# A mixture-of-experts stage: the second expert of each pair fills its slots from the top down

**Trace summary.** The page is one execution under the profiler, slowest core; times in us unless marked ns, Lnnn a source line. Parts: engine busy times, 40 slices in busy tenths (PEclk is TensorE's granted clock), DMA queues, the critical chain, the costliest instruction groups (busy, mean ns, idle before and its releaser), DMA issues. The chain is left out here.

```text
span 1452.2 us, 21884 instructions
## 1 busy us (share of the span) xinstructions
PE 1385.5 (95%) x8426; PEld 954.0 (66%) x8426; DVE 712.9 (49%) x1259; ACT 392.1 (27%) x802; POOL 428.6 (30%) x321
## 2 busy tenths in 40 slices
PE   7999999999999989999999999999999989997886
PEld 5865556886454448877888878888877874332222
DVE  5262562124539987779543333551355463332225
ACT  3323564103343234332120022330354020000002
POOL 3411020720004617565373725133201013221110
PEclk9999999999999999999999999999999999999989
DMA  8225220122111213322514220232224868999996
GB/s 328 81 97 232 91 113 30 60 86 116 58 59 61 85 59 118 127 109 79 226 58 178 87 116 24 93 77 101 102 63 166 316 253 336 418 419 420 422 412 237
DMA packets 48438, 236.57 MB, mean 163 GB/s; under 512 B 12135, under 2 KB 13423, under 8 KB 27600
## 3 DMA queue, kind: packets, MB, share of 16 engines
q1 hardware_dynamic: 42720, 224.54, 39.8%
q0 software_dynamic: 5040, 8.27, 1.6%
q10 hardware_dynamic: 576, 2.36, 0.4%
HBM read 223.72 MB, written 21.51 MB: 169 GB/s over the span
## 5 line engine op out<-in xcount | busy, mean ns | idle before, releaser
L926 PE MATMUL psv<-arena 128*128 128x256 f32 x1648 | 361.1, 379 | 0.0
L926 PEld LDWEIGHTS psv<-arena 128*128 128x128 f32 x1648 | 313.0, 190 | 43.3 <-issue 1.0
L2694 DVE TENSOR_TENSOR arena<-arena,psv 128x512 f32<-128x512 f32 (+1 forms) x99 | 68.6, 693 | 275.1 <-PE psv L926 272.9
L888 PE MATMUL psv<-arena,wslot 128*128 128x512 f32 x384 | 170.7, 598 | 0.0
L1579 PE MATMUL pss<-arena 128*64 128x512 f32 x432 | 121.8, 634 | 15.6 <-DMA arena<-w_expert_in 14.9
L888 PEld LDWEIGHTS psv<-arena,wslot 128*128 128x128 f32 x384 | 71.2, 190 | 83.2 <-issue 82.9
L888 PE MATMUL pss<-arena 128*128 128x512 f32 (+1 forms) x256 | 106.1, 567 | 1.0 <-ACT arena L2057 1.0
L2926 DVE SCALAR_TENSOR_TENSOR arena<-psv,ccols,arena 128x510 f32<-128x510 f32 (+1 forms) x96 | 71.9, 749 | 50.0 <-ACT arena L2113 46.7
L926 PE MATMUL psv<-arena,wslot 128*128 128x256 f32 x384 | 86.3, 380 | 2.3 <-DVE arena L2694 1.3
L1579 PEld LDWEIGHTS pss<-arena 128*64 128x64 f32 x432 | 38.1, 145 | 70.7 <-issue 70.6
L1922 ACT ACTIVATE arena<-pss 128x512 f32<-128x512 f32 (+2 forms) x89 | 51.5, 579 | 112.8 <-PE pss L888 55.3
(11 more groups left out here) (425 smaller groups left out, 2070.5 us busy)
## 6 DMA issues: line engine op xcount, KB each, us to landing
wslot<-w_blocks SPq DMA_DIRECT2D x56, 1024.0 KB, 5.1
arena<-w_blocks SPq DMA_DIRECT2D x30, 1024.0 KB, 5.6
arena<-w_expert_out SPq DMA_DIRECT2D x29, 1024.0 KB, 25.2
arena<-w_expert_in SPq DMA_DIRECT2D x28, 1024.0 KB, 26.3
arena<-w_expert_in SPq DMA_DIRECT2D x28, 512.0 KB, 7.7
arena<-w_expert_in SPq DMA_DIRECT2D x6, 2048.0 KB, 24.6
y_dram<-arow SPq DMA_DIRECT2D x1, 4096.0 KB
arena<-c_pool SPq DMA_DIRECT2D x4, 1024.0 KB, 9.3
```

The costliest lines, as they stand in the source:

```text
L888: m = mm(o, l, r, start=(n == 0), stop=(n == len(pairs) - 1))
L926: m = mm(o[:, j * HALF_T:(j + 1) * HALF_T], l[:, c, j * P:(j + 1) * P], r[:, c, :], start=new and j == 0 and c == 0, stop=j == 1 and c == ...
L2694: L.did(V.tensor_tensor(o, x, y, ALU.add), *sig)
```

**Old kernel.**

- time, median of 3 runs: 1451.22 us (1451.13 to 1451.55)
- span of the profiled execution: 1452.2 us
- PE busy: 1385.5 us, 95%
- DVE busy: 712.9 us, 49%
- ACT busy: 392.1 us, 27%
- POOL busy: 428.6 us, 30%
- DMA: 236.57 MB, mean 163 GB/s
- packets of DMA under 512 B: 12135 of 48438

**Reference program.**

```python
def hier_moe(h, w_rg, w_re, w_e_in, w_e_out):
    t = h.reshape(-1, D)
    pg = jax.nn.softmax((t @ w_rg).astype(jnp.float32), axis=-1)
    gp, gi = lax.top_k(pg, 1)
    le = (t @ w_re).astype(jnp.float32).reshape(-1, N_GROUPS, EXPERTS_PER_GROUP)
    le = jnp.take_along_axis(le, gi[:, :, None], axis=1)[:, 0]
    ew, ei = lax.top_k(jax.nn.softmax(le, axis=-1), TOP_K_INNER)
    ew = ew / jnp.sum(ew, axis=-1, keepdims=True)
    weights = gp * ew
    eid = gi * EXPERTS_PER_GROUP + ei
    gates = jnp.einsum('tk,tke->et', weights, jax.nn.one_hot(eid, N_EXPERTS, dtype=jnp.float32))

    def body(acc, inp):
        wi, wo, ge = inp
        a, u = jnp.split(t @ wi, 2, axis=-1)
        return acc + ((jax.nn.silu(a) * u) @ wo) * ge[:, None], None

    y, _ = lax.scan(body, jnp.zeros(t.shape, jnp.float32), (w_e_in, w_e_out, gates))
```

**Patch.** Expert 1 of each pair now puts its first token in slot 63 and goes downwards. For that there is a second slot matrix beside each of the two: `rplaced_up` and `rkept_up`, written by the same comparison through a view with its last axis reversed. TensorE takes the reversed one for the upper half; in the first of the two products, all matmuls of expert 0 now come ahead of those of expert 1. The mask product on GpSimd is made for each expert by itself, reversed for the second.

```diff
--- before.py
+++ after.py
@@ -558,6 +558,8 @@
             return wout[2 * (n % RING) + x][:, c, :]
 
         rkept = at(14 * K, NT, 2, CAP)
+        rkept_up = at(12 * K, NT, 2, CAP)
+        rplaced_up = at(10 * K, 2 * NT, CAP)
         mask_t = at(14 * K, NT, P)
         mask = arow.rearrange("p a n -> p (a n)").rearrange("p (t x n) -> p t x n", t=NT, x=2)
         last_wt = picked.rearrange("p t n -> p (t n)")[:, 0:4 * NT].rearrange("p (t k x) -> p t k x", t=NT, k=2)
@@ -1547,12 +1549,12 @@
             hold("v", 2)
 
             o = bank("v")
-            L.need(s["first_ready"])
-            for t in range(NT):
-                for k in range(2):
-                    slots = rtok[:, t, k, :].rearrange("p (i x) -> p i x", x=2)
-                    for x in range(2):
-                        m = mm(o[x * CAP:(x + 1) * CAP, 0:NP], rplaced[:, 2 * t + k, :], slots[:, :, x],
+            for x in range(2):
+                L.need(s["first_ready"])
+                for t in range(NT):
+                    for k in range(2):
+                        slots = rtok[:, t, k, :].rearrange("p (i x) -> p i x", x=2)
+                        m = mm(o[x * CAP:(x + 1) * CAP, 0:NP], (rplaced, rplaced_up)[x][:, 2 * t + k, :], slots[:, :, x],
                                start=(t == 0 and k == 0), stop=(t == NT - 1 and k == 1))
             m.then_inc(s["full_v"], 1)
 
@@ -1562,7 +1564,7 @@
                 for k in range(2):
                     slots = tok_at[:, t, k, :, :].rearrange("p r (i x) -> p (r i) x", x=2)
                     for x in range(2):
-                        m = mm(o[x * CAP:(x + 1) * CAP, 0:ROUNDS * NP], rkept[:, t, k, :], slots[:, :, x],
+                        m = mm(o[x * CAP:(x + 1) * CAP, 0:ROUNDS * NP], (rkept, rkept_up)[x][:, t, k, :], slots[:, :, x],
                                start=(t == 0 and k == 0), stop=(t == NT - 1 and k == 1))
             m.then_inc(s["full_s"], 1)
 
@@ -2636,10 +2638,14 @@
 
                 return last_wt[:, :, k, x:x + n].unsqueeze(3).broadcast_to([P, NT, n, CAP])
 
-            L.did(TT(mask, rkept[:, :, 0, :].unsqueeze(2).broadcast_to([P, NT, 2, CAP]), per_slot_of(0, 0, 2), ALU.mult))
+            up = slice(None, None, -1)
             for x in range(2):
-                part = rkept[:, :, 0, :]
-                L.did(TT(part, rkept[:, :, 1, :], per_slot_of(1, x, 1)[:, :, 0, :], ALU.mult))
+                n = up if x else slice(None)
+                L.did(TT(mask[:, :, x, n], rkept[:, :, 0, :], per_slot_of(0, x, 1)[:, :, 0, :], ALU.mult))
+            for x in range(2):
+                n = up if x else slice(None)
+                part = rkept[:, :, 0, n]
+                L.did(TT(part, rkept[:, :, 1, n], per_slot_of(1, x, 1)[:, :, 0, :], ALU.mult))
                 L.did(TT(mask[:, :, x, :], mask[:, :, x, :], part, ALU.add), s["table_ready"] if x else None)
             last = last_of(pool)
 
@@ -3350,7 +3356,8 @@
             rnd, slf = tround.rearrange("p t k -> p (t k)"), slot_f.rearrange("p t k -> p (t k)")
             L.did(V.tensor_reduce(slot_f, rplace, AXX, ALU.add))
             places = over(const[:, C_IOTA:C_IOTA + CAP], 2 * NT)
-            L.did(V.tensor_tensor(rplaced, along(slf, CAP), places, ALU.is_equal), s["first_ready"])
+            for held_at in (rplaced, rplaced_up[:, :, ::-1]):
+                L.did(V.tensor_tensor(held_at, along(slf, CAP), places, ALU.is_equal), s["first_ready"])
 
             L.did(V.tensor_reduce(tmax[:, 2:3], b[:, NT * NE:(NT + 1) * NE], AXX, ALU.max), s["free_v"])
             scale(rthr, iota[:, 1:ROUNDS], float(CAP))
@@ -3381,7 +3388,8 @@
             L.did(V.tensor_reduce(tmax[:, 3:4], tmax[:, 8:8 + ROUNDS], AXX, ALU.add))
             L.did(V.tensor_scalar(turns_u[:, 1:2], tmax[:, 3:4], float(HALF), -1.0, ALU.mult, ALU.add))
             L.did(V.tensor_copy(turns_u[:, 0:1], tmax[:, 3:4]), s["turns_ready"])
-            L.did(V.tensor_tensor(rkept.rearrange("p t k n -> p (t k) n"), along(fst, CAP), places, ALU.is_equal))
+            for held_at in (rkept, rkept_up[:, :, :, ::-1]):
+                L.did(V.tensor_tensor(held_at.rearrange("p t k n -> p (t k) n"), along(fst, CAP), places, ALU.is_equal))
             for t in range(NT):
                 mul(tok_at[:, t], rtok[:, t].unsqueeze(2).broadcast_to([P, 2, ROUNDS, NE]),
                     rround[:, 2 * t:2 * t + 2, :].unsqueeze(3).broadcast_to([P, 2, ROUNDS, NE]), s["table_ready"])
```

**Effect.** New time over old: 1.0014, so close to no change.

| | before | after |
|---|---|---|
| time, median of 20 runs each | 1451.87 us | 1453.69 us |
| ratio after to before | | 1.0014 (1.0008 to 1.0020) |
| span of the profiled execution | 1452.2 us | 1451.9 us |

What follows compares the result with a forecast made beforehand. VectorE's back-to-back work before the expert loop, then the saturated weight stream, were taken as the bound; two added comparisons, 2 x 0.69 = 1.4 us, move the end to 1452.6 us, 8 times in 10 between 1447.5 and 1455.5.

Steps and rivals of the forecast that it cites:

- The price: Between routing and expert loop: a second comparison on VectorE, made twice, costs about 0.7 us each, 1.4 us in all.
- the way to the other side: Software queue: reversal evens the DMA load, takes some 5 us off the most loaded engine, end at 1447.8; faster 0.30.
- The link through TensorE's queue: Before the expert loop: table product takes 3.68 us, first pair's transposes directly behind it, so that pair starts 1.4 us later.
- What restarts the stream: Input to the expert loop: first pair frees the weight buffers; DMA 0.63 busy from 1200 to 1210, full at 419 GB/s afterwards.
- the sum of the forecast: Whole kernel: the end moves by 2 x 0.69 = 1.4 us, to 1452.6 us.
- Nothing absorbs it: From first pair to kernel end: the DMA stream is full afterwards, so the whole 1.4 us delay reaches the end.
- The reordered product: First product on TensorE: separate groups per expert lose their overlap, but stay inside the time VectorE is busy.
- The places of the rows: Gathers and scatters: where filled rows lie could outweigh the delay; merely other, no faster engines leave 1.4 us, slower ones add.

**Why the prediction was right: two comparisons on the path that the weight stream waits for.**

The main cause of the slowdown is the second one-hot comparison, made twice on VectorE between routing and the expert loop. Added alone to the kernel before, into matrices that nobody reads, the two made it slower by 1.7 us, ratio 1.0012 (1.0003 to 1.0021); the whole change made it slower by 2.0 us, ratio 1.0014 (1.0008 to 1.0020).

- The price. Each added comparison was put at 0.7 us, 1.4 in all. The pair takes 1.42 us where one took 0.69, and the first transposes of the expert loop start 11.95 us after the first comparison instead of 10.50: 1.45 us. The forecast of 1452.6 us was 1.4 above the 1451.22 of the first three runs. By 20 runs on each side the kernel before is at 1451.87 and the changed one at 1453.69, inside the forecast range. The slowdown of 2.0 us has an interval of 1.2 to 2.9 us, so it fits the 1.4 and doesn't prove them. The sum for the way to the other side was off by a little: 1452.6 less a fifth of 23 us is 1448.0, not 1447.8.
- The link through TensorE's queue. The forecast said that the table product (TensorE's second product, which multiplies the token numbers by the matrix of all rounds) stands directly ahead of the transposes of the first pair. With one comparison made six times behind the first gather's list, the gather started at the same distance as in the changed kernel, and the transposes came 3.62 us later, right after the table product. The time was 5.7 us above the kernel before (ratio 1.0039, 1.0025 to 1.0052; 4.9 us by the medians), against 5.0 by the same sum.
- What restarts the stream. The forecast said that the first pair frees the weight buffers. That is only half of it. The DMA moved 424 GB/s in the 2 us from 1190 us, and 25 GB/s from 1200 to 1202 us in the kernel before, 0 in the changed one. What ended this gap was a load of output weights that doesn't wait for the pair: the sync queue holds it until ScalarE has copied the result of the table product. It started 10.90 us after the first comparison before, and 12.34 us in the changed kernel. The refills of the input weights do wait for the pair; the first came 1.20 us late and not 1.45, because the first transposes took 1.32 us instead of 1.97, at a granted clock of 0.82 instead of 0.50. Both hang on the table product, so the sum of the forecast stays.
- Nothing absorbs it. By the times this fits: 1.7 us (0.4 to 3.0) where the two comparisons alone had moved the first pair by 1.44 us, and 5.7 us (3.6 to 7.5) where seven, one in front of the index list and six behind it, had moved it by 5.07. The traces back it less evenly. In the 200 us from the first comparison the sync queue moved 72.59 MB in the kernel before, 71.88 with the two comparisons alone and 70.81 with the comparison made six times; at the 419 GB/s of the full stream that is 1.7 and 4.2 us of stream missing. In the changed kernel it moved 72.41 MB, and 72.48 in a second trace, so only 0.4 and 0.3 us are missing, and with its instructions but plain slots 71.96 MB, 1.5 us. Why the two traces with reversed slots lost less stream stays open; the times don't follow it.
- The reordered product. The forecast held it to be hidden behind VectorE. It grew from 1.11 to 2.07 us and ended at 1192.13; VectorE came to its result at 1192.47, without waiting. This was close: 0.34 us were left. With this order and the split mask work alone the kernel was at ratio 1.0006 (0.9997 to 1.0015) and the transposes 10.43 us after the comparison. The mask product grew from 1.05 to 1.32 us, with 3 us of idle time behind the mask work.
- The places of the rows. The strongest way to the other side, 5 us won by an evener load of the DMA engines, did not come. With all the change's instructions and plain slots the kernel was at 1.0017 (1.0008 to 1.0026); with the slots reversed, at 1.0014 and again at 1.0012 (1.0003 to 1.0021). By these ratios the places are worth 0.4 to 0.7 us, less than the intervals resolve; the medians of the kernels with plain and with reversed slots, run beside one another, are 1453.88 and 1453.85 us. In the full stream the DMA moved 419 GB/s both in the kernel before and in the changed one. The Trainium skill, "DMA: Bandwidth & Descriptors", section "The descriptor swizzle", says that a transfer of 1 MiB to 128 partitions gives partitions 0 to 63 to engines 0 to 7 and partitions 64 to 127 to engines 8 to 15, four neighbouring partitions at a time. If the gathers and scatters followed that rule, the reversal would only swap loads among the upper eight and even nothing out. The times, equal within their intervals, agree with it; no run here shows single engines.

What stays open: with the reversed slots and the copies made on ScalarE, the kernel was at 1.0007 (0.9998 to 1.0016). Its transposes were 0.24 us late. Whether the placement, the order and the mask work together still cost some tenths of a microsecond or more, these runs can't tell: the interval reaches to 2.3 us. Nor does any single trace show the delay at its end. From the first comparison to the last instruction it is 262.1 us in the kernel before, 262.7 in the changed one, 261.8 with the two comparisons alone and 259.0 with only the order and the mask work changed. That the delay reaches the end is carried by the times alone.

**What to carry to other kernels.**

Look for the stage in which the memory stream has run dry and waits for one chain: there a fraction of a microsecond on a mostly idle engine (VectorE was 49% busy over the span) can reach the end undiminished, even 250 us later, as far as these intervals resolve it. Before building a second form of a matrix there, ask which engine idles at that moment; a copy on ScalarE took 0.63 us in 6.43 us of idle time and gave back 1.21 of the 1.45 us. When the stream restarts, ask the queue which wait holds each transfer: here one waited for the first pair and an earlier one for a copy on ScalarE. For differences near the spread of single runs, compare distances between rows of the same stage, not the spans of two traces.

**What the runs showed of the hardware.**

- The clock that is granted to TensorE at the same instruction differs between traces, and its price is larger than this change. The output product of the second-last pair took 5.35 us in the kernel before, at a mean granted clock of 0.68, and 3.65 us in the changed one, at 1.00; but also 5.26 us (0.69) with the two comparisons alone and 3.65 us (1.00) with only the order and the mask work changed, so it does not go with the change. It goes with what the engine did before: in the four traces with 5.26 to 5.35 us TensorE had waited 4.09 to 4.25 us for the input weights of that pair, in the four with 3.65 us it had waited 2.57 to 2.65 us. The first layer's matmuls lie between the wait and the output product:

```profile
1400.48 8.78 PE L1581 MATMUL pss<-arena 128*64 128x512 f32 x32 [4.25 <-DMA arena<-w_expert_in]
...
1411.69 5.26 PE L1600 MATMUL psv<-arena 128*64 128x512 f32 x16 [0.79 <-ACTq L240]
```

```profile
1398.45 8.72 PE L1579 MATMUL pss<-arena 128*64 128x512 f32 x32 [2.58 <-DMA arena<-w_expert_in]
...
1409.63 3.65 PE L1598 MATMUL psv<-arena 128*64 128x512 f32 x16 [0.82 <-ACTq L240]
```

  The first is the timeline of the kernel before with two comparisons more, the second that of the kernel before with only order and mask work changed.
- A gap on TensorE in front of the expert loop was followed by the lower of its two clock levels: the table product, after 4.94 us of idle time in the kernel before and 5.43 us in the changed one, ran at a granted clock of 0.50 both times and took 3.68 us.
- The small product of 32 passes, at a granted clock of 1.00 both times, took 1.11 us with the two 64-column halves in alternation and 1.80 us with one half after the other, in the run that changed only this order and the mask work and so had no second matrix to wait for. In the changed kernel it took 2.07 us at a granted clock of 0.82.
- A slot left out of an indirect transfer still is a small packet: the software queue shows 5040 packets both before and after, while the bytes fell by 0.12 MB and the count under 512 B rose by 31.
